# A transformer trunk on one core: each feed-forward's first column as two parts, one from the residual before the sum and one from what the sum adds, and another order in attention

## What was changed

For each feed-forward the first column `h @ w_gate` is taken apart: with x = `X` + `M`·`R1`, it is gain·`X` times the weight (`old_part`, 24 matmuls on bank 5, the first 6 of them between the mixer's last column and its sum's end) plus `R1` times gain·`M` times the weight (`added_part`, 24 matmuls on a bank of the ring). ScalarE and VectorE split gain·`X` (`old_upper`, `old_lower`) into `XH2` and `XL2` late in the mixer, and gain·`M` (`added_upper`, `added_lower`) into the new tiles `MH` and `ML`, block by block as `M` is written; the last block's upper part stands between the Ln and the Exp of the root. VectorE joins the two (`first_of_sum`: times `R1`, plus the other) before it sums the new squares, and multiplies with `R2` at the eviction. The first group made block by block is now columns 1 to 3. In attention, TensorE makes the first scores before it waits for the banks of the products before; ScalarE copies the last stick pair's transposed weights between two exponentials; VectorE takes the fill of `g` 3 between two fronts and leaves out a weight split there; and the waits for the fill's banks stand at the output product's first part.

```diff
         HRAW = sb("HRAW", aS + 6 * KB_, 3, SEQ)
 
+        MH = [sb(f"MH{i}", at, KT, SEQ, dt=f32r) for i, at in enumerate((aS + LINE, aA + 32 * KB_))]
+        ML = [sb(f"ML{i}", at, KT, SEQ, dt=f32r) for i, at in enumerate((aS + LINE + 8 * KB_, aA + 40 * KB_))]
+
         XR = sb("XR", aA, KT, SEQ)
         XC = sb("XC", aA + 8 * KB_, KT, SEQ)
         CH = sb("CH", aA + 16 * KB_, KT, SEQ, dt=f32r)
...
                 last = product3(out, k, [(kt, xh(kt), xl(kt)) for kt in range(KT)])
                 last.then_inc(halves_done, 1)
 
-            def last_column(k, out, xh, xl, w, pb, sq, *key):
+            def last_column(k, out, xh, xl, w, pb, sq, *key, between=lambda: None):
 
                 pe.wait_ge(lo_ready, SPLITS[k])
                 sums = None
...
+                between()
                 post_sum_end(sums, w, sq)
 
             def first_block(l):
...
             def nl(kt, h=0):
                 return XL2[:, kt, :]
 
+            def old_part(i, kts):
+
+                k = AT[f"gate_up{i}"]
+                out = take(5) if 0 in kts else BANK[5]
+                if 0 in kts:
+                    pe.wait_ge(lo_ready, SPLITS[k])
+                    pe.wait_ge(old_lo, KT * (i + 1))
+                for kt in kts:
+                    for p, (w, x) in enumerate(((hi_of(k), XH2), (hi_of(k), XL2), (lo_of(k), XH2))):
+                        last = mm(out[:, 0:SEQ], w[:, kt * P:(kt + 1) * P], x[:, kt, :], start=kt == 0 and p == 0, stop=kt == KT - 1 and p == 2)
+                if KT - 1 in kts:
+                    last.then_inc(old_done, 1)
+
+            def added_part(i):
+
+                k = AT[f"gate_up{i}"]
+                out = take(banks.ring(RING))
+                for kt in range(KT):
+                    pe.wait_ge(more_lo, KT * i + kt + 1)
+                    for p, (w, x) in enumerate(((hi_of(k), MH[i]), (hi_of(k), ML[i]), (lo_of(k), MH[i]))):
+                        last = mm(out[:, 0:SEQ], w[:, kt * P:(kt + 1) * P], x[:, kt, :], start=kt == 0 and p == 0, stop=kt == KT - 1 and p == 2)
+                last.then_inc(halves_done, 1)
+
             def pre_normed(k0, ring):
 
                 outs = [take(banks.ring(ring))[:, 0:SEQ] for _ in range(3)]
...
 
             def ffn(i):
                 k0 = AT[f"gate_up{i}"]
-                pre_normed(k0, RING)
-                for h in range(4, 2 * FB):
+                old_part(i, range(2, KT))
+                added_part(i)
+                pre_normed(k0 + 1, RING)
+                for h in range(5, 2 * FB):
                     column(k0 + h, take(banks.ring(RING))[:, 0:SEQ], nh, nl)
                 k0 = AT[f"down{i}"]
                 outs = {}
...
                             token_rows(AT["rel_v"] + 2 * i + half, half, outs)
                             yield
 
-                for b in (0, 1, 2, 3, 6, 7):
-                    pe.wait_ge(bank_free[b], banks.n[b])
+                before = [(b, banks.n[b]) for b in (0, 1, 2, 3, 6, 7)]
                 fill = other_half()
 
                 def filled(count):
...
                 rows_free = banks.n[3]
                 for g in range(-1, 4):
                     scores(g + 1)
+                    if g < 0:
+                        for b, count in before:
+                            pe.wait_ge(bank_free[b], count)
                     filled(FILLED[g + 1][0])
                     if g >= 0:
                         turn(g)
                         filled(FILLED[g + 1][1])
                         weigh(g)
-                for b in FILL:
-                    pe.wait_ge(bank_free[b], banks.n[b])
                 k0 = AT["attn_out"]
-                outs = [take(b)[:, 0:SEQ] for b in FILL]
+                outs = []
                 order_ = (4, 5, 6, 7, 0, 1, 2, 3)
                 first3 = some_columns(k0, outs, lambda kt, h: AH[:, kt, :], lambda kt, h: AL[:, kt, :], order_)
 
                 def out_part():
+                    if not outs:
+                        outs.extend(take(b)[:, 0:SEQ] for b in FILL)
                     kt = next(first3, None)
                     if kt is not None:
                         pe.wait_ge(bank_free[3], rows_free + (kt + 4) % 8 + 1)
...
                     out_part()
                 for i in range(3, 7):
                     column(k0 + i, take((0, 1, 2, 6, 7)[i % 5])[:, 0:SEQ], lambda kt: AH[:, kt, :], lambda kt: AL[:, kt, :])
-                last_column(k0 + 7, take(2)[:, 0:SEQ], lambda kt: AH[:, kt, :], lambda kt: AL[:, kt, :], SEQ, PB_, SQ2)
+                last_column(k0 + 7, take(2)[:, 0:SEQ], lambda kt: AH[:, kt, :], lambda kt: AL[:, kt, :], SEQ, PB_, SQ2,
+                            between=lambda: old_part(0, range(2)))
 
             def recurrence():
                 k0 = AT["rg_x"]
...
                     pe.wait_ge(y_lo, 1 + kt // 2)
                 for i in range(3, 7):
                     column(k0 + i, take(banks.ring(RING))[:, 0:SEQ], lambda kt: CH[:, kt, :], lambda kt: CL[:, kt, :])
-                last_column(k0 + 7, take(banks.ring(RING))[:, 0:SEQ], lambda kt: CH[:, kt, :], lambda kt: CL[:, kt, :], SEQ, PB_, SQ2)
+                last_column(k0 + 7, take(banks.ring(RING))[:, 0:SEQ], lambda kt: CH[:, kt, :], lambda kt: CL[:, kt, :], SEQ, PB_, SQ2,
+                            between=lambda: old_part(1, range(2)))
 
             for l in range(DEPTH):
                 first_block(l)
...
 
-            def norm_root(b, out, ready, scale=1.0 / D):
+            def old_upper(i, k):
+
+                act.wait_ge(halves_done, AT["attn_out"] if i == 0 else AT["rg_out"])
+                A(XH2[:, k, :], X[:, k, XT], ACT.Copy, scale=vec("ffnpre", KT * i + k)).then_inc(old_hi, 1)
+
+            def added_upper(i, k, b):
+
+                act.wait_ge(bank_free[b], banks.n[b])
+                A(MH[i][:, k, :], M[:, k, :], ACT.Copy, scale=vec("ffnpre", KT * i + k)).then_inc(more_hi, 1)
+
+            def norm_root(b, out, ready, scale=1.0 / D, between=lambda: None):
 
                 take(b)
                 act.wait_ge(sum_ready, n.next(sum_ready))
                 A(out[:, :], BANK[b][:, 0:SEQ], ACT.Ln, bias=EPS, scale=scale).then_inc(bank_free[b], 1)
+                between()
                 act.wait_ge(bank_free[b], banks.n[b])
                 A(out[:, :], out[:, :], ACT.Exp, scale=-0.5).then_inc(ready, 1)
 
...
                     normed_block(m, b, gain)
                     if m < KT - 1:
+                        added_upper(1, m, b)
+                    if m < KT - 1:
                         hi_upto(k0 + m + LEAD)
 
-            def next_upper(gain):
+            def next_upper(gain, i=None):
 
                 for c, (k0, k1) in enumerate(CHUNKS):
                     act.wait_ge(x_new, n.next(x_new))
+                    if c == 0 and i is not None:
+                        act.wait_ge(old_done, i + 1)
                     for k in range(k0, k1):
                         A(XH2[:, k, :], X[:, k, XT], ACT.Copy, scale=gain(k)).then_inc(nh_ready, 1)
                     if k1 % 2 == 0:
                         A(SQ2[:, k1 - 2:k1, :], X[:, k1 - 2:k1, XT], ACT.Square).then_inc(xsq_ready, 1)
 
-            def boundary(gain, k_next, scale=1.0 / D, more=0):
-                norm_root(4, R1, r1_ready, scale)
-                next_upper(gain)
+            def boundary(gain, k_next, scale=1.0 / D, more=0, i=None):
+                if i is not None:
+                    take(5)
+                    last = ((0, 1, 2, 6, 7)[(KT - 1) % 5], RING[(banks.turn - 1) % len(RING)])[i]
+                    norm_root(4, R1, r1_ready, scale, lambda: added_upper(i, KT - 1, last))
+                else:
+                    norm_root(4, R1, r1_ready, scale)
+                next_upper(gain, i)
                 hi_upto(k_next + LEAD - 1 + more)
                 norm_root(5, R2, r2_ready)
 
             def ffn(i):
                 k0 = AT[f"gate_up{i}"]
-                boundary(lambda k: vec("ffnpre", KT * i + k), k0)
+                boundary(lambda k: vec("ffnpre", KT * i + k), k0, i=i)
                 tables("silu_and_others")
                 for h in range(2 * FB):
                     b = banks.ring(RING)
...
                         weights(h + 1, n5)
                     else:
                         exponentials(h)
+                        keys(2 * g)
+                        keys(2 * g + 1)
                         exponentials(h + 1)
                         filled(FILLED[g + 1][0])
-                        keys(2 * g)
-                        keys(2 * g + 1)
                         hi_upto(AT["rel_v"] + 3 + LEAD)
                     filled(FILLED[g + 1][1])
                     if g >= 0:
...
                     if g < 7:
                         exponentials(2 * g + 2)
                         exponentials(2 * g + 3)
+                    if g == 7:
+                        for k in range(3):
+                            old_upper(0, k)
                     pair(g)
+                for k in range(3, KT):
```

(64 more changed lines are left out.)

## The computation

```python
def rmsnorm_2(x, g):
    xf = x.astype(jnp.float32)
    y = xf * lax.rsqrt(jnp.mean(xf * xf, axis=-1, keepdims=True) + RMS_EPS)
    return (y * g.astype(jnp.float32)).astype(x.dtype)

def attention_mixer(h, w_in, rel_bias, w_out):
    ...
    out_a = chunked_relpos_attention(qa, ka, va, rel_bias)
    out_b = stick_breaking_attention(qs, ks, vs)
    return jnp.concatenate([out_a, out_b], axis=-1) @ w_out

def swiglu(h, w_gate, w_up, w_down):
    return (jax.nn.silu(h @ w_gate) * (h @ w_up)) @ w_down

def second_block(x, ...):
    for layer in range(DEPTH):
        ...
        h = rmsnorm_2(x, norm_mix_pre[layer])
        m = attention_mixer(...) if layer % 2 == 0 else recurrent_mixer(...)
        x = x + rmsnorm_2(m, norm_mix_post[layer])
        h = rmsnorm_2(x, norm_ffn_pre[layer])
        f = swiglu(h, ffn_w_gate[layer], ffn_w_up[layer], ffn_w_down[layer])
        x = x + rmsnorm_2(f, norm_ffn_post[layer])
    return x
```

## Where the time went without the edit

| | before |
|---|---|
| median of 3 runs | 1513.34 us |
| profiled execution, its own time | 1514.64 us |
| its span, first to last instruction | 1512.8 us |
| mean granted TensorE clock | 0.981 |
| TensorE matmuls busy | 1429.8 us (95%), 9888 matmuls |
| VectorE busy | 901.1 us (60%) |
| ScalarE busy | 719.2 us (48%) |
| chain that ended last | PE 86%, DVE 8%, ACT 3% |

### One profiled run, no edit

One profiled execution on the slowest core, in us unless ns is written; L12 is line 12 of the kernel. 1 busy time (PEld: TensorE's weight loads), 2 busy tenths in 40 slices (PEclk: granted clock), 3 DMA queues, 4 the chain that ended last, 5 costly groups with the idle time before them and its releaser, 6 DMA issues.

```text
span 1512.8 us, 23748 instructions
## 1 busy us (share of the span) xinstructions
PE 1429.8 (95%) x9888; PEld 1241.4 (82%) x9888; DVE 901.1 (60%) x1496; ACT 719.2 (48%) x1152; POOL 92.1 (6%) x125
## 2 busy tenths in 40 slices
PE   4999999899999997999999999988999989899997
PEld 2666666788887784787899989878999989899997
DVE  4444764255464627586377758866766568867642
ACT  4433333432425335444464655665444468644442
POOL 0100000000000020000000020001221000112200
PEclk9999999899999999999999999999999999999999
DMA  8423333122223351332255555424666725366651
GB/s 330 139 94 130 139 113 124 56 84 84 71 83 111 97 200 68 111 99 75 79 167 154 183 208 190 137 85 162 193 194 219 237 72 180 124 195 195 195 183 55
DMA packets 58841, 212.56 MB, mean 141 GB/s; under 512 B 6448, under 2 KB 7728, under 8 KB 58736
## 3 DMA queue, kind: packets, MB, share of 16 engines
q1 hardware_dynamic: 57408, 205.29, 41.5%
q0 software_dynamic: 1328, 5.77, 1.1%
HBM read 209.98 MB, written 1.05 MB: 139 GB/s over the span
## 4 chain that ended last, share of the span: by engine, by line
PE 86%; DVE 8%; ACT 3%; issue 1%; DMA 1%; SPq 1%; ACTq 0%; DVEq 0%
PE B L660 55%; PE B L678 8%; PE B L1092 7%; PE B L804 3%; DVE WL L1887 2%; PE B L1075 1%; PE B L884 1%; PE B L1103 1%; PE B L871 1%; PE B L690 1%; DMA RAW<-wstream 1%; PE B L739 1%; ACT WH L1289 1%; PE B L998 1%; PE B L1065 1%
## 5 line engine op out<-in xcount | busy, mean ns | idle before, releaser
L1887 DVE TENSOR_TENSOR WL<-RAW,WH 128x1024 fp32r<-128x1024 f32 x336 | 410.6, 1230 | 311.3 <-ACT WH L1289 310.7
L660 PE MATMUL B<-XH,WH 128*128 128x256 f32 (+1 forms) x1600 | 505.2, 316 | 3.8 <-DVE ZG L2032 2.5
L660 PE MATMUL B<-XH,WL 128*128 128x256 f32 (+1 forms) x1600 | 489.7, 306 | 0.0
L660 PE MATMUL B<-XL,WH 128*128 128x256 f32 (+1 forms) x1600 | 489.5, 306 | 0.0
L1289 ACT ACTIVATE WH<-RAW 128x1024 fp32r<-128x1024 f32 x336 | 346.8, 1054 | 105.5 <-DMA RAW<-wstream 105.0
L660 PEld LDWEIGHTS B<-XH,WH 128*128 128x128 f32 x1600 | 301.8, 189 | 30.8 <-issue 7.8
L660 PEld LDWEIGHTS B<-XL,WH 128*128 128x128 f32 x1600 | 301.8, 189 | 21.2 <-issue 6.0
L660 PEld LDWEIGHTS B<-XH,WL 128*128 128x128 f32 x1600 | 301.8, 189 | 16.2
L678 PE MATMUL B<-XH,WH 128*128 128x256 f32 (+1 forms) x208 | 72.4, 348 | 25.3 <-DVE XL L2330 13.3
L1092 PE MATMUL B<-HH,WH 128*128 128x256 f32 x304 | 84.3, 277 | 0.0
L1092 PE MATMUL B<-HL,WH 128*128 128x256 f32 x304 | 84.3, 277 | 0.0
(11 more groups left out here) (326 smaller groups left out, 2419.6 us busy)
## 6 DMA issues: line engine op xcount, KB each, us to landing
RAW<-wstream SPq DMA_DIRECT2D x384, 512.0 KB, 3.6
X<-x_t SPq DMA_DIRECT2D x4, 512.0 KB, 7.6
SW<-small POOLq DMA_DIRECT2D x2, 896.0 KB, 7.4
SW<-small POOLq DMA_DIRECT2D x2, 768.0 KB, 6.2
BT<-rel POOLq DMA_DIRECT2D x1, 1024.0 KB, 14.9
X<-consts POOLq DMA_DIRECT2D x1, 768.0 KB, 8.5
out_t<-X SPq DMA_DIRECT2D x3, 256.0 KB, 2.4
BT<-rel POOLq DMA_DIRECT2D x1, 512.0 KB, 10.7
```

Of the source, the lines that this page charges most:

```text
L660: last = mm(out, w, x, start=i == 0, stop=i == len(pairs) - 1)
L1887: v.tensor_tensor(lo_of(h), raw_of(h), hi_of(h).bitcast(f32), ALU.subtract).then_inc(lo_ready, 1)
```

## Timing with the edit

The change takes 1506.44 us, the median of 5 runs (1504.05 to 1507.88), against 1513.34 us of the kernel before (5 runs beside it, 1509.95 to 1513.73): the medians differ by 6.9 us. It is faster, inside the forecast range. The profiled execution took 1507.88 us.

The account below looks back on a forecast made before the run. TensorE was taken to bound the kernel except at the norms and attention's second half, where it waits for ScalarE and VectorE. 1513.3 less 5.1 (feed-forwards) less 2.5 (attention) gave 1505.7 us, range 1502.5 to 1510.0.

Parts of the forecast that it names:

- Main cause at the feed-forwards: Each feed-forward's start: 48 matmuls fill 5.9 us, replacing a 2.7 us column; 3.2 us net, less about 0.3 us.
- The other 2.1 us at each start: First 72 matmuls after the sum: 10.26 us instead of 8.2, the surplus counted as time in which TensorE could work.
- The root: First root at each feed-forward: splitting the last block between its halves makes later splits 0.4 us late, costing about 0.3 us.
- The squares: Ahead of the second feed-forward: ScalarE's added pass per column delays the last squares and GpSimd's partial sum; 0.7 us taken off.
- Attention: New order shortens waits for value copies (1.3 us), transposed weights (1.8), softmax scaling (part of 3.2); 2.5 of 6.3 us counted.

## Looking back

### Why the prediction was right, and where its terms were off

- **The outcome.** 1505.7 us was forecast, from 5.1 us at the feed-forwards and 2.5 us in attention; 1506.44 was measured, 6.9 us less than before. Both halves carry it. With attention's new order alone the kernel was 4.5 us faster (ratio 0.9970, 0.9959 to 0.9981); with the split columns alone it was faster too (0.9953, 0.9938 to 0.9968). In the trace of the change the split columns give 3.6 us net and the order 3.9 us. Both numbers put the whole lengthening of the output products to the columns. The total came out near the forecast because two terms were off in opposite ways, and that is luck.
- **Main cause at the feed-forwards.** TensorE stood still for 0.5 and 3.3 us at each start, while the sum, the root, the adding and the splits went on. 48 matmuls that need neither the root nor the new residual now stand there, and they replace 24 that came later. The first feed-forward's start is 2.4 us shorter, the second's 2.9; the forecast had 2.9 each. The first start gave less because the 72 matmuls behind its gap had taken 9.82 us; the forecast took the 10.26 us of the second for both. The step, filling the idle time at the price of one column, held.
- **The other 2.1 us at each start were misread.** The prediction counted the surplus of the first 72 matmuls (10.26 us where 8.2 would do) as time in which TensorE could work. TensorE was at work then, for some 3 us at a granted clock of 0.50 after its idle time. With 24 useless matmuls in that idle time the clock stayed at 1.00, and yet the 72 ended at almost the same time, 14.2 us after the last column where it had been 14.3 and 14.7: the splits then held them. So the surplus had two causes over each other, and keeping the clock up was not enough to win it. The 48 matmuls of the change fill it: the next 72 then take 8.5 us without a wait for a split and end 14.6 us after the last column, about when they ended before, with one column more done by then. The Trainium skill, "TensorE: Matmul & The Clock Gate", section "What's actually happening", says that "the default state is throttled, and activity releases the throttle"; the trace of the kernel before agrees, with 0.50 after 3.3 us of idle.
- **The root.** A delay of 0.4 us through the additional pass between Ln and Exp was to cost 0.3 us per start. The delay was 0.26 us, and it cost nothing that the traces show, as no wait for the splits is left at either start.
- **The squares.** 0.7 us were taken off, ahead of the second feed-forward alone, for squares that come later. The mixer's output product took 1.2 us longer ahead of the first and 0.5 ahead of the second, 1.7 us in all: the term was too small, and the larger part lay where none was expected. Ahead of the first the main cause is ScalarE's additional pass per column, which makes the sixth square 1.8 us later: with those passes put behind that square the wait of 0.9 us for GpSimd's partial sum of the squares was gone and the output product took 17.86 us in place of 19.05. The order has a part in it, as with attention's new order alone the product took 0.35 us longer than before. Ahead of the second, putting the passes later left the wait of 0.3 us, as GpSimd's own pass grew to 5.89 us beside VectorE's weight splits.
- **Attention.** 2.5 us were counted out of 6.3 us of waits; it was 3.9 us. The first scores no longer wait for the value copies (1.5 us), and the second half is 2.4 us shorter, since a weight split and a value copy no longer stand ahead of the softmax scaling. The mechanism was right, the size too small.
- **What stays open.** With the split columns alone the median fell by 6.9 us, though the stretches that they touch account for 3.8; the change, which has attention's order besides, was only 0.7 us faster than it (1506.44 against 1507.17) where the traces give the order 3.0 to 3.9. The granted clock bears on this. With the columns alone all six runs list a mean of 0.986 or 0.987, the five of the change 0.982 to 0.986. Over the 23 runs of the kernel before, time falls by about 1.1 us for each 0.001 of mean clock, so the 0.0023 between the two means would be worth about 2.5 us; this is an estimate from these numbers. In the profiled execution the clock did not fall between 660 and 740 us, in code that no edit touches, where it was 0.96 in the kernel before and 0.96 and 0.91 in the change. Why it falls in some executions and not in others was not tried. So 6.9 us is not what the columns alone are worth.

### What to carry to other kernels

Where a norm's root stands between two products, the part of the next product that needs only the old residual, and the part that needs only what is added, can be made while the root is on its way, at the price of making one column twice; here it paid, with 3.8 us of idle time against 2.7 us for that column. Work put into an idle time has to take the place of later work: 24 useless matmuls that only kept the clock up gave nothing, as the splits behind them came no sooner. Before additional passes are hung on an engine that is not the bottleneck, look for what else it feeds late in that stage; here it was a partial sum on a third engine.

### What the runs showed of the hardware

GpSimd and VectorE held each other up. GpSimd's addition of 128x512 took 1.30 us in the kernel before (1024.74 to 1026.04), with VectorE idle for most of it, and 5.89 us, the longest, in the run with the splits made later (1293.92 to 1299.81), while VectorE ran four weight splits back to back and went straight on to six splits:

```profile
1294.03 4.63 DVE L1952 TENSOR_TENSOR WL<-RAW,WH 128x1024 fp32r<-128x1024 f32 x4
1298.57 5.03 DVE L2427 SCALAR_TENSOR_TENSOR ML<-M,V,MH 128x256 fp32r<-128x256 f32 x6
```

The other way round, in VectorE's timeline of the change the same split takes 0.48 us, and 1.52 us where GpSimd's first pass (1019.99 to 1022.59) is under way:

```profile
1019.81 0.48 DVE L2423 SCALAR_TENSOR_TENSOR ML<-M,V,MH 128x256 fp32r<-128x256 f32 x1
...
1021.34 1.52 DVE L2423 SCALAR_TENSOR_TENSOR ML<-M,V,MH 128x256 fp32r<-128x256 f32 x1
```

The Trainium skill, "SBUF — State Buffer", section "SBUF: two separate sides", describes a port pair that the two share as an exclusive lock, held for a whole instruction, which VectorE takes for instructions with two inputs in SBUF when GpSimd reads SBUF. These splits have two such inputs, and the trace agrees with that: the split that took 1.04 us more ends at 1022.86, 0.27 us after GpSimd's pass.

The granted clock also differs between executions in stretches that are alike. Behind the same wait of TensorE of about 2.5 us, in code that no edit touches, the clock from 692 to 696 us was 0.57 to 0.66 in four of the six profiled executions and 1.00 in the two others (the columns alone, and the splits made later). The recurrence's start, which no edit touches either, took from 15.87 to 16.96 us over the six, from its last square to the middle of its fourth column.
